# Attention values: exponentials as the stationary operand, normalisation by a column, and an earlier place for the third chunk's bias rows

## The edit

`Vs` holds 64 value columns and a column of ones for each head. In `pv` a 128 x 128 piece of `PT` is now the stationary operand and 65 columns of `Vs` move, in four matmuls for a full item and three for a diagonal one; the result has queries on partitions, and its 65th column is the sum. `norm` takes the reciprocal of that column and multiplies, into a bf16 tile `AO` for two heads. A new step `at`, put four items after the odd head's `norm`, transposes `AO` on TensorE (four transposes per head pair and chunk) and copies the result to `ATT` on VectorE. Separately, `gate_rows(2)`, which makes the third chunk's bias rows, moves ahead: from after the fourth chunk's second key tile to after the third chunk's third value tile; the attention stream is still let into the third chunk at the old place.

```diff
--- before.py
+++ after.py
@@ -20,6 +20,7 @@
 KB = 1024
 LAG = 5
 NPT = 6
+VW = 66
 
 
 class Stream:
@@ -162,7 +163,6 @@
         take("gT", c)
         put("gT", c)
         P.ended("gT", c)
-        done.add(("R", c))
 
     wm_next = [0]
 
@@ -238,6 +238,8 @@
         for g in range(3):
             yield from u_tile(2, g)
             yield from v_tile(2, g + 1)
+            if g == 1:
+                gate_rows(2)
         yield from u_tile(2, 3)
         yield from v_tile(3, 0)
         yield from u_tile(3, 0)
@@ -245,8 +247,7 @@
         yield from u_tile(3, 1)
         yield from v_tile(3, 1)
         yield from kq(3, (1, 0))
-        gate_rows(2)
-        yield 2
+        done.add(("R", 2))
         yield from u_tile(3, 2)
         yield from v_tile(3, 2)
         yield from u_tile(3, 3)
@@ -258,7 +259,7 @@
         yield from kq(3, (0, 1))
         yield from kq(3, (1, 1))
         defer(2, lambda: (gate_scores(3), wm_load()))
-        defer(9, lambda: gate_rows(3))
+        defer(9, lambda: (gate_rows(3), done.add(("R", 3))))
         yield from merge(0)
 
     def attention(price):
@@ -271,14 +272,26 @@
             put("pv", i)
             return b % 2 == 1 and (i + 1 == n or items[i + 1][2] != b)
 
-        ready = []
+        ready, turned = [], []
+
+        def turn(i):
+            while turned and turned[0][0] <= i:
+                tile = turned.pop(0)[1]
+                take("at", *tile)
+                put("at", *tile)
+                P.ended("at", *tile)
+
         for i, (c, h, b, p) in enumerate(items):
             while ("R", c) not in done:
                 yield None
             P.take(i % 2, "s", i)
             put("s", i)
             while ready:
-                put("norm", *ready.pop(0))
+                c_, h_ = ready.pop(0)
+                put("norm", c_, h_)
+                if h_ % 2 == 1:
+                    turned.append((i + 4, (c_, h_ // 2)))
+            turn(i)
             if i >= 3 and items[i - 3][2] == items[i - 3][3]:
                 put("causal", i - 3)
             if i >= LAG and pv(i - LAG):
@@ -292,7 +305,10 @@
         for i in range(n - LAG, n):
             if pv(i):
                 put("norm", *items[i][:2])
+                turned.append((n + 1, (3, H // 2 - 1)))
             yield 1
+        yield 4
+        turn(n + 1)
 
     def o_mm(t):
         for hv in range(2):
@@ -528,7 +544,7 @@
 
     xc = [T(f"xT{c}", [128, 8, 512], BF16, (4 + 8 * c) * KB) for c in range(4)]
     kh = T("k", [128, 8, S_], BF16, 36 * KB)
-    Vp = T("Vp", [128, 16, 4, 192], BF16, 68 * KB)
+    Vs = T("Vs", [128, 16, H, VW], BF16, 68 * KB)
     qall = T("q", [128, 2, 8, 512], BF16, 92 * KB)
     qc = [qall[:, i, :, :] for i in range(2)]
     PL = [T("PL0", [128, 4, 1024], BF16, 108 * KB), T("PL1", [128, 4, 1024], BF16, 124 * KB)]
@@ -549,8 +565,7 @@
     PT0 = 193 * KB + 512
     PT = [T(f"PT{i}", [128, 512], BF16, PT0 + i * KB) for i in range(NPT)]
     bT = T("bT", [128, 512], BF16, PT0 + 10 * KB)
-    nt = T("nt", [128, 512], F32, PT0 + 6 * KB)
-    nb = T("nb", [128, 512], F32, PT0 + 8 * KB)
+    AO = [T(f"AO{i}", [128, 4, 128], BF16, PT0 + (6 + i) * KB) for i in range(3)]
     gm = T("gm", [128, 4, 64], F32, PT0 + 10 * KB)
     srt = T("srt", [128, 4, 64], F32, PT0 + 11 * KB)
     bsel = T("bsel", [128, 4, 64], BF16, PT0 + 12 * KB)
@@ -616,7 +631,7 @@
     conv0, gelud, rooted = sem("conv0"), sem("gelud"), sem("rooted")
 
     cleared, s_spread, halved, roped, kmbd_out = (sem(n) for n in ("cleared", "s_spread", "halved", "roped", "kmbd_out"))
-    gated_blk, selected, psubbed, masked, normed = (sem(n) for n in ("gated_blk", "selected", "psubbed", "masked", "normed"))
+    gated_blk, selected, psubbed, masked, normed, at_out = (sem(n) for n in ("gated_blk", "selected", "psubbed", "masked", "normed", "at_out"))
     merged, res_out, var_out, shift_out, scaled_row = (sem(n) for n in ("merged", "res_out", "var_out", "shift_out", "scaled_row"))
     conv2, h_out, dn_out, dvar_out, dve_out, final = (sem(n) for n in ("conv2", "h_out", "dn_out", "dvar_out", "dve_out", "final"))
 
@@ -644,6 +659,8 @@
             return expd, a[0] + 1
         if k == "acc":
             return normed, nth[("norm",) + a] + 1
+        if k == "at":
+            return at_out, nth[tile] + 1
         if k in ("ga", "gp"):
             return tanhd, nth[("tanh",) + a + (k,)] + 1
         if k in ("ya", "yp"):
@@ -694,8 +711,8 @@
             return hst[g][kind][:, :, c * 512:(c + 1) * 512]
         return kst[:] if kind == 0 else qst[g][:]
 
-    def vl(h, kt):
-        return Vp[:, kt, h // 2, (h % 2) * 64:(h % 2) * 64 + 128]
+    def q_sums(acc):
+        return acc[:, 0:4 * VW].rearrange("p (q d) -> p q d", d=VW)
 
     def tensor_program(eng):
         e = Waits(eng)
@@ -808,20 +825,22 @@
                 if p == b:
                     e.wait_ge(masked, nth["causal", i_] + 1)
                     e.wait_ge(v_out, nth["v_out", p // 2, 2 * (p % 2) + 1] + 1)
-                o_ = (b % 2) * 256
                 pt = PT[i_ % NPT]
                 last = i_ + 1 == n_items or items[i_ + 1][2] != b
-                if b == 0:
-                    mm(acc[:, 0:128], vl(h, 0), pt[:, 0:128], True, True)
-                    mm(acc[:, 128:256], vl(h, 0), pt[:, 128:256], True, False)
-                    i = mm(acc[:, 128:256], vl(h, 1), pt[:, 256:384], False, True)
-                elif p == b:
-                    mm(acc[:, o_:o_ + 256], vl(h, 2 * p), pt[:, 0:256], True, False)
-                    i = mm(acc[:, o_ + 128:o_ + 256], vl(h, 2 * p + 1), pt[:, 256:384], False, last)
-                else:
-                    mm(acc[:, o_:o_ + 256], vl(h, 2 * p), pt[:, 0:256], False, False)
-                    i = mm(acc[:, o_:o_ + 256], vl(h, 2 * p + 1), pt[:, 256:512], False, last)
+                for kt, qt, at in ((0, 0, 0), (0, 1, 128), (1, 1, 256)) if p == b else ((0, 0, 0), (0, 1, 128), (1, 0, 256), (1, 1, 384)):
+                    o_ = (2 * (b % 2) + qt) * VW
+                    i = eng.matmul(acc[:, o_:o_ + 65], pt[:, at:at + 128], Vs[:, 2 * p + kt, h, 0:65],
+                                   start=p == b and (kt, qt) == (0, 0), stop=last and kt == 1, skip_group_check=True)
                 i.then_inc(valued, 1)
+            elif k == "at":
+                c, hp = a
+                take_bank(st)
+                e.wait_ge(ident_in, 16)
+                e.wait_ge(normed, nth["norm", c, 2 * hp + 1] + 1)
+                pT = ps[bank[st]][:, :].bitcast(BF16)
+                for qt in range(4):
+                    i = eng.transpose(pT[:, qt * 128:(qt + 1) * 128], AO[nth[st] % 3][:, qt, :], identb[:])
+                i.then_inc(tile_done, 1)
             elif k in ("ga", "gp"):
                 half, j, tl, d0 = a
                 tile = (k, half, j, tl)
@@ -839,7 +858,7 @@
                 half, j, tl = a
                 n = half * 8 + j
                 take_bank(st)
-                e.wait_ge(normed, (2 * half + tl + 1) * H)
+                e.wait_ge(at_out, (2 * half + tl + 1) * H // 2)
                 for ct in range(4):
                     i = mm(ps[bank[st]][:, :], wm[n % 3][:, 16 + ct, :], ATT[half][:, ct, tl * 512:(tl + 1) * 512], ct == 0, ct == 3)
                 i.then_inc(tile_done, 1)
@@ -939,9 +958,7 @@
             elif k == "v_out":
                 c, r = a
                 tile_ready("v", c, r)
-                ov = Vp[:, 4 * c + r, :, :]
-                ov = bass.AP(ov.tensor, ov.offset, [list(ov.ap[0]), [192, 4], [128, 2], [1, 64]])
-                act(ov, ps[bank["v", c, r]][:, :].rearrange("p (a b c) -> p a b c", b=2, c=64), AF.Copy).then_inc(v_out, 1)
+                act(Vs[:, 4 * c + r, :, 0:64], ps[bank["v", c, r]][:, :].rearrange("p (h d) -> p h d", d=64), AF.Copy).then_inc(v_out, 1)
             elif k == "u_out":
                 c, g = a
                 U_ = Ub[g % 2]
@@ -1089,7 +1106,7 @@
         for n in range(2):
             eng.memset(qc[n][64:72, :, :], 0.0).then_inc(cleared, 1)
             eng.memset(kmbd[n][:], 0.0).then_inc(cleared, 1)
-        eng.memset(Vp[:].rearrange("p t r c -> p (t r) c")[:, :, 64:128], 1.0).then_inc(cleared, 1)
+        eng.memset(Vs[:].rearrange("p t h c -> p (t h) c")[:, :, 64:66], 1.0).then_inc(cleared, 1)
         spread(0)
         for st in steps:
             k, a = st[0], st[1:]
@@ -1182,20 +1199,22 @@
                 tt(dg, dg, tri2, ALU.min).then_inc(masked, 1)
             elif k == "norm":
                 c, h = a
-                acc = ps[bank["acc", c, h]]
+                hp = nth["at", c, h // 2]
+                acc = q_sums(ps[bank["acc", c, h]])
+                rc = rs[:, 4 * (h % 2):4 * (h % 2) + 4]
                 e.wait_ge(valued, last_of[c, h] + 1)
-                lo, oo = (64, 0) if h % 2 == 0 else (0, 64)
-                osl = slice(oo, oo + 64)
-                n_, m_, r_ = nt[osl, :], nb[osl, :], rs[osl, :]
-                mark(eng.transpose(n_, acc[lo:lo + 64, :]))
```

(14 more changed lines are left out.)

## What the kernel has to compute

```python
z = x @ w_in[l]
q = apply_rope(heads(z[..., :o0]), cos, sin)
k = apply_rope(heads(z[..., o0:o1]), cos, sin)
v = heads(z[..., o1:o2])
gate = einsum('bhsd,bhnd->bhsn', q, k_mean)      # top 3 of the fully past blocks
...
p = softmax(concatenate([s_sel, s_own], -1))     # s = q . k / 8, not selected: -1e30
o = einsum('bhqnk,bhqnkd->bhqd', p_sel, v_sel) + einsum('bhqk,bhkd->bhqd', p_own, v_own)
...
mix = (g_attn * (o @ w_branch_attn) + g_pool * y_pool) @ w_out
x = layer_norm(ALPHA * x + mix);  x = layer_norm(ALPHA * x + conv_ffn(x))
```

## Where the time went without the edit

| | before |
|---|---|
| time, us: median of 3 (lowest to highest) | 984.4 (980.49 to 1101.81) |
| the profiled execution: time; span of its slowest core | 980.48; 978.9 |
| busy: PE, PEld | 929.7 us (95%), 474.2 us (48%) |
| busy: DVE, ACT, POOL | 585.9 us (60%), 458.8 us (47%), 227.7 us (23%) |
| granted TensorE clock, mean of the core | 0.99 or a little above on all 8 cores |
| chain that ended last | PE 80%, DMA 6%, DVE 4%, issue 4%, SPq 2%, POOL 2%, ACT 1% |

### Its profile

How to read it: one execution, slowest core, us unless ns; L and a number is a source line. 1 busy time by engine, 2 the same in 40 slices (tenths; PEclk the granted TensorE clock), 3 DMA queues, 4 the chain that set the end, 5 groups by cost and what they waited for, 6 DMA issues and landing times.

```text
span 978.9 us, 15852 instructions; the slowest of 8 cores (972.1 to 978.9 us)
## 1 busy us (share of the span) xinstructions
PE 929.7 (95%) x5014; PEld 474.2 (48%) x5014; DVE 585.9 (60%) x1055; ACT 458.8 (47%) x839; POOL 227.7 (23%) x233
## 2 busy tenths in 40 slices
PE   3998998699999999999999999999999999999997
PEld 1444554466666664444444444444444444444443
DVE  6838766364533332566368788763777666664766
ACT  2255677467777762244544565661003555554000
POOL 5624645112111122254413323220000000000000
PEclk9999999799999999999999999999999999999999
DMA  8972100322211139565366664599334645450221
GB/s 132 187 128 55 54 3 24 72 49 53 49 33 34 33 74 196 139 179 136 113 124 151 134 136 90 99 215 168 108 108 129 103 70 84 69 86 1 96 99 65
DMA packets 30960, 94.87 MB, mean 97 GB/s; under 512 B 4880, under 2 KB 8336, under 8 KB 30240
## 3 DMA queue, kind: packets, MB, share of 16 engines
q0 software_dynamic: 12688, 52.70, 32.3%
q1 hardware_dynamic: 18192, 41.17, 13.2%
HBM read 125.11 MB, written 16.78 MB: 145 GB/s over the span
## 4 chain that ended last, share of the span: by engine, by line
PE 80%; DMA 6%; DVE 4%; issue 4%; SPq 2%; POOL 2%; ACT 1%; DVEq 0%; ACTq 0%; POOLq 0%
PE ps L704 79%; DMA wout<-wout 3%; SPq L1449 2%; DMA xT<-xT 2%; DMA q<-hst 1%; POOL P L1328 1%; DVE t L1071 1%; DMA q<-bT 1%; PE ps L872 1%; DVE cbuf L1074 1%; DVE hT L1071 1%; ACT cbuf L912 0%; DVE row L1074 0%; DVE PT L1071 0%; DVE nt L1190 0%
## 5 line engine op out<-in xcount | busy, mean ns | idle before, releaser
L704 PE MATMUL ps<-x1T,wgu 128*128 128x512 bf16 x1408 | 311.2, 379 | 4.6 <-DVE hT L1071 4.2
L704 PEld LDWEIGHTS ps<-x1T,wgu 128*128 128x128 bf16 x1408 | 136.9, 98 | 172.2 <-issue 9.4
L1074 DVE SCALAR_TENSOR_TENSOR cbuf<-abuf,small,cbuf 128x512 f32<-128x512 f32 x176 | 145.5, 827 | 99.3 <-ACT cbuf L912 89.0
L912 ACT ACTIVATE PT<-ps 128x512 bf16<-128x512 f32 (+1 forms) x288 | 154.2, 572 | 95.5 <-PE ps L704 92.8
L704 PE MATMUL ps<-xT,wm 128*128 128x512 bf16 x512 | 126.2, 379 | 0.0
L704 PE MATMUL ps<-q,k 72*128 72x256 bf16 x576 | 107.7, 268 | 14.5 <-DMA q<-bT 11.3
L704 PE MATMUL ps<-PT,Vp 128*128 128x256 bf16 (+1 forms) x584 | 106.2, 265 | 5.5 <-DVE PT L1071 5.4
L912 ACT ACTIVATE abuf<-ps 128x512 f32<-128x512 f32 x88 | 52.4, 596 | 109.7 <-PE ps L704 106.4
L1325 POOL DMA_DIRECT2D wgu<-wgu x44 | 24.0, 546 | 292.0 <-PE ps L704 291.8
L704 PEld LDWEIGHTS ps<-q,k 72*128 72x128 bf16 x576 | 55.7, 98 | 61.8 <-issue 17.7
L1328 POOL TENSOR_TENSOR mix<-m,m 128x512 bf16<-128x512 f32 x32 | 41.6, 1300 | 178.2 <-DVE m L1074 178.2
(11 more groups left out here) (111 smaller groups left out, 1042.2 us busy)
## 6 DMA issues: line engine op xcount, KB each, us to landing
wgu<-wgu POOLq DMA_DIRECT2D x44, 512.0 KB, 6.2
wm<-wm POOLq DMA_DIRECT2D x16, 768.0 KB, 7.1
xres<-x SPq DMA_DIRECT2D x16, 512.0 KB, 5.8
x1s<-row SPq DMA_DIRECT2D x16, 512.0 KB, 2.9
row<-x1s SPq DMA_DIRECT2D x16, 512.0 KB, 4.6
out<-row SPq DMA_DIRECT2D x32, 256.0 KB, 2.0
wda<-wd POOLq DMA_DIRECT2D x5, 512.0 KB, 7.6
wdb<-wd POOLq DMA_DIRECT2D x3, 768.0 KB, 20.4
```

The source lines that it names most:

```text
L704: return eng.matmul(out, lhsT, rhs, start=start, stop=stop)
L912: return eng.activation(out=out, in_=in_, func=func, bias=bias, scale=scale)
L1074: return eng.scalar_tensor_tensor(out=out, in0=in0, scalar=scalar, in1=in1, op0=op0, op1=op1)
```

## Expected

The prediction took TensorE to bound the kernel in the attention stretch. Its terms, -30 + 5 - 13 + 2 - 2 + 4 = -34 us, gave 950 us, with a range of 941 to 965 us.

## Measured

The edit saved 3.1% of the run time.

| | before | after |
|---|---|---|
| time, us: median of 4 (lowest to highest) | 983.59 (980.49 to 1101.81) | 953.92 (949.7 to 1112.76) |
| ratio, 95% interval | | 0.9694 [0.9638, 0.975] |
| spans of the eight cores in the profiled execution | 972.1 to 978.9 | 943.7 to 950.9 |
| granted TensorE clock, mean of a core | 0.990 to 0.993 | 0.990 to 0.996 |

The highest times on both sides are executions in which one die ran at a lower clock; the ratios leave such executions out. The kernel became 3.1% faster, some 30 us.

What follows compares the result with a forecast made beforehand.

Steps and rivals of the forecast that it cites:

- Value matmuls: Attention values on TensorE: 504 wide and 80 half-wide matmuls, 60 us, become 1088 of 65 columns, 30 us; 30 us saved.
- Transposes: Attention on TensorE: 64 added transposes at 77 ns each cost 5 us.
- Bias rows: Third chunk's bias rows: DMAs issued some 25 us earlier remove TensorE's 11.3 us wait and 1.6 us at low clock, 13 us.
- new wait: The bias rows' transpose in its new place, right behind the selection on VectorE: 2 us of wait added.
- VectorE's shorter normalisation: Attention on VectorE: mostly off the path, but takes 2 us from the 5.4 us value matmuls wait for the causal step.
- ScalarE's denser exponentials: Attention on ScalarE: exponentials denser against a faster TensorE, scores with only two buffers; 4 us lost.
- The way to the other side: Value matmuls: short load and matmul do not overlap, 53 ns each, 58 us, nothing saved; about 975 us, within 2% (chance 0.06).

## Looking back

### Why the prediction was right

The forecast was 950 us (941 to 965), faster by over 2%; measured were 953.9 us, ratio 0.9694 [0.9638, 0.975]. The main cause of the measured gain is the number of columns that TensorE moves for the values: 139,264 before, 70,720 after. With the new value step alone the kernel took 957.6 us against 981.3 us (0.9762); with everything of the change but 128 moving columns instead of 65 it took 972.1 us (0.9906), and its attention stretch, from the first to the last exponential, was 23.1 us longer than with 65. That is the larger part of the 34.1 us that this stretch lost with the whole change; moving only the bias rows brought 10.6 us of it.

- **Value matmuls, forecast -30 us.** This step of the forecast took 110 ns for each 256-column matmul before and assumed 28 ns for a 65-column one, from sixteen block-score matmuls that start 25 ns apart though each has its own weight load. Measured: four in 0.12 us, three in 0.09 us, 30 ns each, so 224 full items save 0.10 us each and 64 diagonal ones about 0.07, some 27 us. The mechanism held; the size was 3 us too large.
- **Transposes, forecast +5 us.** The forecast took 77 ns each, the mean record of the kernel's other transposes. In undisturbed places four take 0.22 to 0.23 us, so 64 take some 3.6 us.
- **Bias rows, forecast -13 us and +2 us for a new wait.** The forecast had TensorE's 11.3 us wait for the bias rows, and the low clock behind it, vanish when their moves are issued earlier. Taken alone this was right: moving only the bias rows shortened the stretch by 10.6 us, with a new wait of 1.9 us for the selection. But it is not what the move adds to the new value step: there it is worth 5.3 us (276.1 against 270.8 us), since the new value step by itself had already cut the wait from about 11 to 4.9 us. The forecast put the wait down to the key moves ahead in the same queue; they do hold the rows' moves until 167.5 us, but about half of the wait came from two 768 KB weight loads of another queue, issued while the last bias moves were. Putting just these loads later in the kernel before took the wait from 10.3 to 12.5 us down to 6.3 us, though the loads then came too late and the time stayed. With both parts in, the new wait for the selection was 0.3 us on two cores and gone on the others; the normalisation ahead of the selection takes 0.6 us of VectorE there instead of 2.3 us.
- **VectorE's shorter normalisation, forecast -2 us; ScalarE's denser exponentials, forecast +4 us.** TensorE's wait for the causal step went from 5.4 to 4.5 us, that for the exponentials from 1.0 to 1.5 us, so both terms were too large and ScalarE cost next to nothing. A loss that the forecast did not name: 2.3 of the 4.5 us are one wait of a value matmul for the causal step behind a pooling step of VectorE that waits for GpSimd, and behind it TensorE runs for some 3 us at half the clock (0.86 on the mean of 10 us and 0.94 on that of the next 5 us), which costs about 1.7 us more.
- **Sum.** -34 us was forecast and the stretch lost 34.1 us. With the bias rows moved first, they brought 10.6 us (11 forecast) and the new value step another 23.6 us (23 forecast); in the other order it is 28.8 and 5.3 us, because the two parts share a wait. That the value step comes out so close is in part luck: its matmuls saved 3 us less than forecast, the transposes cost over 1 us less, and the net loss of 2 us charged for VectorE and ScalarE came out near nothing, since waits that went away balance the new ones and the lower clock. The time itself fell by only some 30 us: in the profiled executions the part behind the attention grew by 3.3 us, a term that the prediction did not have, and the part ahead of it by 1.7 us, which is scatter. The 16 new transposed tiles shift the PSUM bank rotation of all later tiles by 16 places; setting the rotation back brought 2.6 of the 3.3 us back, 2.2 us in one wait of the feed-forward part.
- **The way to the other side** was that a short matmul does not hide its load, 53 ns each. The forecast gave about 975 us for it; its own terms add up to about 978 us, which changes no conclusion. The trace after refutes it with 30 ns, and the kernel with 128 columns shows that the columns set the price at the same number of loads.

### What to carry to other kernels

Where TensorE is the limit, count the moving columns of both operand orders: attention values with the exponentials stationary move 65 columns per 128 x 128 piece instead of 128, and the extra weight loads showed no price here (30 ns a matmul, each with its own load); look for a group of short matmuls with own loads in the trace to read that price. A wait that two causes share must not be booked in full to either: change the timing of one and the other's collision may vanish or come back elsewhere, so parts tried alone need not add up. A tile added to a shared bank rotation moves every tile behind it; compare the stretches that were not touched.

### What the runs showed of the hardware

- With a 128-column weight load for every matmul, matmuls started 30 ns apart at 65 moving columns, 57 ns at 128 and, in the block scores, 25 ns at 32; the number of loads was the same at 65 and 128. The Trainium skill, page "TensorE: Matmul & The Clock Gate", section "Wait — 56ns, not 53.3ns?", gives columns over 2.4 GHz plus about 2.5 ns and a floor near 25 ns for distances between matmuls; an estimate by that rule for 65 columns is 29.6 ns, and the trace agrees with its 30 ns. The same page's section "Back-to-back issue gap" has about 81 ns for 128 columns with their loads; the 57 ns of this case differ, and the measurement decides.
- TensorE's granted clock fell from 1.00, the level of 2.4 GHz, to 0.50, that of 1.2 GHz, behind a wait of 2.28 us, on all eight cores (0.86 on the mean of the 10 us around it on core 0). It stayed at 1.00 on all eight around the wait at the same place in the kernel with 128 columns, 1.74 us.
- Eight moves of 8 KB were held up by two 768 KB loads of another queue issued about 1 us ahead of the last move's issue: TensorE went on 6.3 us after the last issue (core 5), and 1.3 us after it where the loads went out behind the last issue.
